# Later ScalarE copies in the projection blocks, and a DRAM zero fill moved behind the second head group

**Trace summary.** How to read it: one execution, slowest core, us unless ns; L and a number is a source line. 1 busy time by engine, 2 the same in 40 slices (tenths; PEclk the granted TensorE clock), 3 DMA queues, 4 the chain that set the end, 5 groups by cost and what they waited for, 6 DMA issues and landing times.

```text
span 1676.3 us, 18167 instructions
## 1 busy us (share of the span) xinstructions
PE 1471.7 (88%) x7056; PEld 861.2 (51%) x7056; DVE 500.6 (30%) x1204; ACT 477.2 (28%) x847; POOL 197.9 (12%) x234
## 2 busy tenths in 40 slices
PE   5799899899799989789999985999999599999964
PEld 2465467556457755454333334577775354334324
DVE  1546773243964310310000001643332500000003
ACT  1436643234663210311111111533431311111111
POOL 0002135000216100010000001033330100000000
PEclk8999898898898989889999997879999799999987
DMA  9222127932114740757999976002113659999952
GB/s 375 78 76 82 57 90 254 374 113 73 66 51 179 291 197 0 300 199 308 400 411 402 403 304 221 35 13 105 66 60 135 269 186 364 399 402 412 401 232 107
DMA packets 65465, 355.61 MB, mean 212 GB/s; under 512 B 7968, under 2 KB 8224, under 8 KB 28256
## 3 DMA queue, kind: packets, MB, share of 16 engines
q1 hardware_dynamic: 48032, 317.68, 48.0%
q10 hardware_dynamic: 13888, 24.13, 4.3%
q0 software_dynamic: 3456, 12.58, 2.0%
HBM read 332.86 MB, written 27.27 MB: 215 GB/s over the span
## 4 chain that ended last, share of the span: by engine, by line
PE 65%; DMA 11%; DVE 10%; ACT 7%; issue 3%; SPq 2%; POOL 1%; ACTq 0%; DVEq 0%; POOLq 0%
PE bank L814 10%; PE bank L1043 9%; DMA ring<-ws 7%; PE bank L1061 5%; PE bank L1094 5%; PE bank L977 5%; PE bank L1255 4%; DMA work<-ws 4%; PE bank L1106 3%; PE bank L618 2%; PE bank L1331 2%; PE bank L1266 2%; PE bank L1031 2%; PE bank L655 1%; PE bank L1276 1%
## 5 line engine op out<-in xcount | busy, mean ns | idle before, releaser
L814 PE MATMUL bank<-hT,ring 128*128 128x384 f32 x768 | 274.3, 515 | 4.8 <-ACTq L1394 3.9
L814 PEld LDWEIGHTS bank<-hT,ring 128*128 128x128 f32 x768 | 152.4, 203 | 108.3 <-issue 22.6
L2351 DVE TENSOR_TENSOR work<-bank,work 128x512 f32<-128x512 f32 x12 | 8.3, 693 | 304.2 <-PE bank L1043 304.2
L1043 PE MATMUL bank<-ring,work 128*128 128x512 f32 x192 | 89.3, 618 | 10.5 <-DMA ring<-ws 10.3
L1043 PE MATMUL bank<-work 128*128 128x512 f32 x192 | 86.8, 604 | 6.3 <-DMA work<-ws 6.1
L977 PE MATMUL bank<-mix,ring 128*128 128x384 f32 x256 | 85.2, 497 | 6.8 <-DVE mix L2220 6.8
L618 PE MATMUL bank<-ring,small 128*32 128x256 f32 x768 | 59.2, 463 | 32.4 <-DMA ring<-ws 25.2
L1255 PE MATMUL bank<-hT,ring 128*128 128x384 f32 x256 | 85.6, 494 | 2.1 <-ACT work L1679 1.4
L1061 PE MATMUL bank<-work 128*64 128x512 f32 x320 | 76.6, 597 | 5.2 <-DMA work<-ws 5.2
L2353 DVE TENSOR_TENSOR work<-bank,work 64x512 f32<-64x512 f32 x20 | 13.7, 684 | 223.7 <-PE bank L1074 115.2
L1818 POOL DMA_INDIRECT mix<-y_slots,flag x12 | 12.0, 1001 | 578.9 <-DMA y_slots<-work 575.8
(11 more groups left out here) (389 smaller groups left out, 2331.3 us busy)
## 6 DMA issues: line engine op xcount, KB each, us to landing
ring<-ws SPq DMA_DIRECT2D x192, 1024.0 KB, 9.8
work<-ws SPq DMA_DIRECT2D x96, 1024.0 KB, 14.0
y_slots<-work ACTq DMA_DIRECT2D x24, 256.0 KB, 7.2
x_slots<-s_gla SPq DMA_DIRECT2D x22, 256.0 KB, 5.2
work<-x_slots ACTq DMA_DIRECT2D x40, 128.0 KB, 6.7
y_slots<-work ACTq DMA_DIRECT2D x40, 128.0 KB, 7.7
work<-x_slots ACTq DMA_DIRECT2D x16, 256.0 KB, 8.0
xT<-x_in SPq DMA_DIRECT2D x2, 1536.0 KB, 9.6
```

Source lines behind the costliest of these rows:

```text
L814: last = mm(bank[b % 2][:, 0:T], w[:, b % 2, k, :], hT[:, k, :], start=(k == 0), stop=(k == KD - 1))
L1043: last = mm(bank[2 + kind][:], xg[p % 2][:, k, :], w[:, k % 4, :], start=(k == 0), stop=(k == KD - 1))
```

**Starting point.**

| what | value |
|---|---|
| time, median of 3 (lowest to highest) | 1678.06 us (1677.85 to 1684.83) |
| profiled execution: its time, its span | 1678.06 us, 1676.3 us |
| TensorE (PE) busy | 1471.7 us, 88% of the span |
| VectorE (DVE), ScalarE (ACT), GpSimd (POOL) busy | 500.6, 477.2, 197.9 us |
| mean granted TensorE clock, of 1 | 0.923 |
| stretch 200 to 240 us: PE busy, granted clock | 37.41 us, 1.00 |
| stretch 280 to 320 us: PE busy, share of DMA engines busy | 32.31 us, 0.97 |
| the zero fill, 22 issues of 256 KB (L555) | begins at 272.20 us, 15.22 us of issuing |

**Computes.**

```python
def _mixer_ab(h, ...):                        # layer 0
    y_br, x_br, qkv, z, a_raw, b_raw = _split(h @ w_in, [...])
    xc = _dwconv(x_br, lru_conv_w, lru_conv_b)
    h_f = _rglru_scan(xc, ...)                # and h_b, backward
    lru_out = gelu(y_br) * (h_f + h_b)
    q, k, v = split(silu(_dwconv(qkv, ...)))  # q and k l2-normed
    o_f, s_f = _gated_delta_rule(q, k, v, g[:, :, 0], beta[:, :, 0], s0[:, 0])   # and o_b
    gdn_out = _gated_rms_norm(o_f + _rev(o_b), z, gdn_norm_g)
    return concatenate([lru_out, gdn_out]) @ w_out

def _gated_delta_rule(q, k, v, g, beta, s0):  # per chunk and head
    A = where(strict, (kb @ k.T) * decay, 0)  # a Gram product
    tmat = triangular_solve(eye + A, eye)     # inverse of a unit lower triangle
    u, w = tmat @ (v * beta), tmat @ (kb * exp(gc))
    qk = (q @ k.T) * decay                    # a Gram product
    # then a scan over the chunks with the state s

def _moe(h, ...):                             # 16 experts, top 2 of each token
    hid = silu(h @ w_gate[e]) * (h @ w_up[e]) * gates
    return sum over e of hid @ w_down[e]
```

**Modification.** ScalarE's loop over the 24 blocks did three kinds of copy at the head of an iteration, before it waited for the block's projection: `take_gram` (bank 6 to SBUF), and in iterations 22 and 23 the copies of the pair products. They now stand at the iteration's end, behind the eviction of the block, the Silu and the LRU gates. VectorE does `mix_y(1)` before `pair_placed` instead of after it. The zero fill of `x_slots` is issued by SyncE after group 1 and the reload of `xT`, ahead of the units of `about`, instead of inside group 0 ahead of that group's units 22 to 31.

```diff
                 for d in range(2):
                     sp.wait_ge(s_done, g * 4 + (d + 1))
                     sp.dma_start(st_gdn[g, d], S1[:, d]).then_inc(state_saved, 16)
-                if g == 0:
-                    zeros, blank = s_gla[GLA_H], x_slots.rearrange("(p r) d -> p (r d)", p=DK)
-                    for r in range(BLANKS):
-                        sp.dma_start(blank[:, r * 512:(r + 1) * 512], zeros.rearrange("p a b -> p (a b)"))\
-                            .then_inc(stored, 16)
                 for i in range(22, GROUP):
                     group_unit(i)
             sp.wait_ge(v_read, 6 * HG)
             sp.dma_start(xT[:], x_in).then_inc(x_loaded, 16)
+            zeros, blank = s_gla[GLA_H], x_slots.rearrange("(p r) d -> p (r d)", p=DK)
+            for r in range(BLANKS):
+                sp.dma_start(blank[:, r * 512:(r + 1) * 512], zeros.rearrange("p a b -> p (a b)"))\
+                    .then_inc(stored, 16)
             stream("about", 1, 8, 0)
...
                 for b in range(24):
-                    if b - 1 in GRAM_AT:
-                        take_gram(GRAM_AT.index(b - 1))
-                    if b == PAIRS_AT + 1:
-                        act.wait_ge(block_products, g * 8 + 1)
-                        for half in range(2):
-                            rows = slice(64 * half + 32, 64 * half + 64)
-                            last = A(Y5[rows, 0:HALF, :].rearrange("p a b -> p (a b)"), bank[2 + half][rows, 0:HALF * 32],
-                                     ACT.Copy, scale=-1.0)
-                        last.then_inc(blocks_scalar, 1)
-                    if b == PAIRS_AT + 2:
-                        act.wait_ge(block_products, g * 8 + 3)
-                        left = bank[2][:, 0:HALF * 32].rearrange("p (n t) -> p n t", n=HALF)
-                        right = bank[3][:, 0:HALF * 32].rearrange("p (n t) -> p n t", n=HALF)
-                        A(other[32:64, :, 0:32], left[32:64], ACT.Copy)
-                        A(N[0:32, 0:HALF, 32:64], left[0:32], ACT.Copy)
-                        A(N[64:96, 0:HALF, 96:128], right[64:96], ACT.Copy).then_inc(blocks_scalar, 1)
                     act.wait_ge(proj_done, g * 24 + (b + 1))
...
                     if b == SUM_LN[1]:
                         act.wait_ge(ss_done, g * 8 + 8)
                         A(rowQ, bank[7][0:8, 0:T], ACT.Ln, bias=cc("eps", rows=8)).then_inc(lnr_done, 1)
+                    if b - 1 in GRAM_AT:
+                        take_gram(GRAM_AT.index(b - 1))
                     if b == COLUMNS_AT + 1:
...
                         last.then_inc(diag_copied, 1)
+                    if b == PAIRS_AT + 1:
...
+                    if b == PAIRS_AT + 2:
...
...
                         pair_taken()
                         mix_y(0)
                     if b == PAIRS_AT + 2:
+                        mix_y(1)
                         pair_placed()
-                        mix_y(1)
```

More of the change, by code:

```diff
@@ L1507, in _ @@
                         last.then_inc(diag_copied, 1)
+                    if b == PAIRS_AT + 1:
+                        act.wait_ge(block_products, g * 8 + 1)
+                        for half in range(2):
+                            rows = slice(64 * half + 32, 64 * half + 64)
+                            last = A(Y5[rows, 0:HALF, :].rearrange("p a b -> p (a b)"), bank[2 + half][rows, 0:HALF * 32],
+                                     ACT.Copy, scale=-1.0)
+                        last.then_inc(blocks_scalar, 1)
+                    if b == PAIRS_AT + 2:
+                        act.wait_ge(block_products, g * 8 + 3)
+                        left = bank[2][:, 0:HALF * 32].rearrange("p (n t) -> p n t", n=HALF)
+                        right = bank[3][:, 0:HALF * 32].rearrange("p (n t) -> p n t", n=HALF)
+                        A(other[32:64, :, 0:32], left[32:64], ACT.Copy)
+                        A(N[0:32, 0:HALF, 32:64], left[0:32], ACT.Copy)
+                        A(N[64:96, 0:HALF, 96:128], right[64:96], ACT.Copy).then_inc(blocks_scalar, 1)
                 act.wait_ge(block_products, g * 8 + 5)
```

**Outcome.** The edit cost 3.2% of the run time.

The changed kernel takes 1736.26 us (1730.5 to 1739.41, four runs), where the kernel before took 1681.44 us beside it. The ratio is 1.0319, with a 95% interval of 1.0271 to 1.0367: 54.8 us slower by the medians. The direction was the forecast one, the size was not: 1712 us was named, 1727 us was the upper bound.

What follows compares the result with a forecast made beforehand. TensorE was taken as nearly always the limit in the 24 projection blocks. Terms of 34 + 8 - 7.7 + 2 gave +36 us, 1714 us; the likeliest time was 1712 us, between 1694 and 1727.

Steps and rivals of the forecast that it cites:

- The direction: Whole kernel: slower than before, by over 0.5% at 0.87; within 0.5% 0.07, faster by over 0.5% 0.06.
- The waits: TensorE's projection blocks, waiting on later Gram and pair copies: about 17 us a group, 34 for two.
- The single long one: Gram product after block 19, its bank copied only after the LRU gates: about 6.5 us of new wait.
- The clock: TensorE blocks behind long waits run slower, 7.92 us against 5.33; three or four cases add about 8 us.
- The fill: Zero fill moved from group 0 to ahead of the output projection's weights: -7.7 and +2 us.
- the wait that the fill caused in group 0: Group 0, TensorE waiting for weights: 7.7 us, which goes when the fill leaves.
- the fill's new place: Ahead of the output projection's weights: 22 issues end near 591, data near 596, about 2 us lost.
- The sum: Whole kernel: 34 + 8 - 7.7 + 2 = +36 us, giving 1714 us.

**Why the prediction had the sign right and the size wrong.**

**The main cause.** ScalarE takes the results of the Gram products and of the pair products (the first steps of the triangle's inverse) out of PSUM later, and TensorE, which needs those banks, stands still and then runs slower. With the Gram copies alone moved the kernel took 33.9 us more, with the pair copies alone 15.5 us more, with the fill alone 4.8 us more; the sum, 54.2 us, is within the noise the 54.8 us of the whole change. So nine tenths of the loss are the order of work on ScalarE, whose own busy time did not change (477.2 and 476.7 us).

**The waits: right.** The prediction derived new waits at two places of each group, the Gram copies (behind the LRU gates and behind blocks 7 and 8) and the pair copies (behind the Gelu, which waits for VectorE), and put them at about 17 us a group (its terms add up to 17.6). The trace has 16: 11.2 us for Gram copies, 6.5 for pair copies and half products, less 1.7 and 0.3 of old waits. The single long one, the Gram product behind the LRU gates, was put at 6.5 us and is 6.4. A copy of 0.6 us queued behind gates of 6 us costs 6 us.

**The clock: the step was mis-sized.** The prediction charged about 8 us for the lower clock behind three or four long waits, taking the 2.6 us that one block lost behind a wait of 6.5 us. It charged nothing behind the short waits. With only the first three Gram copies of each group late, the kernel took 18.7 us more, and in its trace the stretch with these copies takes 16.4 us more in the two groups together: 7.5 us are waits of just 1.87 us each, and 8.9 us are clock. With all Gram copies late 15.5 of the 33.9 us are clock (the waits, less the old ones, are 18.4), and with the pair copies late 7.0 of the 15.5 us (8.5 of waits). That is about 22 us in all, by differences of medians that are each good to some 5 us, where 8 had been charged. The windows of the changed kernel around the first short wait show it (columns: window, length, busy PE, PEld, DVE, ACT, POOL, granted clock, DMA share, GB/s):

```profile
108.00:112.00 4.00, 2.13 (x15) 1.40 (x13) 2.81 (x6) 1.74 (x4) 0.00 (x0) 1.00 0.00 0
112.00:116.00 4.00, 4.00 (x29) 3.61 (x29) 0.11 (x1) 0.00 (x0) 0.00 (x0) 0.68 0.00 0
116.00:120.00 4.00, 4.00 (x7) 2.02 (x6) 0.00 (x0) 0.00 (x0) 0.00 (x0) 0.50 0.60 213
```

and the kernel before, at the same work:

```profile
108.00:112.00 4.00, 4.00 (x38) 3.63 (x36) 2.82 (x6) 1.74 (x4) 0.00 (x0) 1.00 0.00 0
112.00:116.00 4.00, 4.00 (x11) 2.25 (x11) 0.02 (x1) 0.00 (x0) 0.00 (x0) 0.69 0.48 150
116.00:120.00 4.00, 4.00 (x18) 2.64 (x16) 0.00 (x0) 0.76 (x3) 0.00 (x0) 0.89 0.27 113
```

Behind the waits stand small matmuls, of 3, 8 and 128 columns. Even without a wait the granted clock falls from 1.00 (2.4 GHz) to 0.50 (1.2 GHz) for a while after them: a window mean of 0.69 is a mix of both. With a wait of 1.87 us ahead of them it falls at the same time (0.68), but earlier in TensorE's work, among the small matmuls, and it stays down longer: 0.50 over 116 to 120 us, where the kernel before has 0.89. Block 8 takes 8.13 us where it took 7.12. When those waits were filled with matmuls whose result nothing reads, the stretch took, less the length of the extra matmuls, 29.4 and 31.1 us in the two groups, where the kernel before has 29.5 and 31.1 and the late copies alone 38.5 and 38.5. So idle time made the clock loss, not the lateness. The Trainium skill (TensorE: Matmul & The Clock Gate, part 1, What's actually happening) says that a monitor sets the engine's clock gate, to half or to full rate, from how busy the engine has been. The trace agrees: windows over which the granted clock stays level read 0.50 or 1.00, and the stretch with idle time has the lower mean (0.78 for 0.88).

**The fill: the other mis-sized step.** The prediction took 7.7 us off for the wait that the fill caused in group 0, and that went; with the 22 transfers issued behind the projection's weights instead, the kernel took 8.9 us less than before, so the gain was if anything larger (its interval is 5 to 12 us); the granted clock was down to 0.50 behind that wait as well (296 to 304 us of the kernel before). But it charged only 2 us for the fill's new place ahead of the output projection, and there TensorE waited 17.7 us for its first weights instead of 6.8 us for VectorE, with the fill alone moved. The estimate had the fill's last byte in at 596 us on the time scale of the kernel before, 5 us behind its last issue. In group 0 a transfer of the fill did take 5.2 us from issue to landing; behind the reload of `xT` and the weight units still on their way it took 10.4 us. And the projection's first unit of 1 MB comes behind the whole fill: issued at 589.03 us, it let TensorE start at 603.67. With both places compared, ahead of and behind the eight units, the order of issue is worth 13.7 us. The Trainium skill (DMA: Bandwidth & Descriptors, Queues, rings and completion order) says that each DMA engine takes the descriptors of a ring in order; the trace agrees, since all of these transfers come from SyncE, and with the fill issued ahead of the weights the first matmul waited 17.7 us for them, with the fill behind them not at all.

**The sum.** Forecast: 34 of waits, 8 of clock, -5.7 for the fill, 36 us. Measured: some 32 of waits, about 18 of clock (what the waits leave of the 50 us that the order of ScalarE costs), 4.8 for the fill, 54.8 us. The clock's part is less than the 22 us above since the pair waits are longer in the whole change; TensorE's busy time grows by 23 us, 20 of it ahead of the output projection, which is of the same size. The two misses have the same sign, 10 us each, and carry the time past the upper bound.

**What stays open.** The span ends 5.3 us later than the delay at the output projection explains, in stages that the change does not touch. TensorE is busy 3.5 us longer there, but runs of the unchanged kernel differ by up to 11.6 us among themselves, so this is not traced to a cause. Why some small matmuls bring the clock down without any gap is not shown either. The swap on VectorE was only run with the pair copies and has no figure of its own; in that trace VectorE sat idle behind it for 4.5 us, so it is no part of the loss there.

**To carry to other kernels.**

When a reader of a PSUM bank is moved within its engine's program, price it at the full length of what now stands ahead of it, waits of that work on third engines included, and not at its own length. Then look at what TensorE runs next: short gaps ahead of small matmuls cost more in clock (8.9 us) than in waiting (7.5 us). A transfer that nothing needs soon belongs behind, not ahead of, the weights that the next stage starts with: against the fill's first place, in group 0, the same 5.8 MB cost 4.8 us ahead of them and saved 8.9 us behind.

**What the hardware showed that was not expected.**

- A gap of 1.87 us in front of matmuls with 3 to 128 columns was enough to lengthen the stretch at 1.2 GHz: with two such gaps, 3.7 us, the same matmuls from block 7 to block 10 took 38.5 us where they took 29.5 or 31.1, and the mean granted clock was 0.78 for 0.88 or 0.84.
- With the same small matmuls and no gap the clock falls as well, only later: the mean over 112 to 116 us of the kernel before is 0.69 with TensorE busy all of the 4 us.
- A copy from DRAM to DRAM kept the DMA engines full at 303 to 342 GB/s (585 to 600 us, with the fill alone moved), where weights into SBUF reached 426 right behind it.
